# Order of the two token halves in the dense matmuls of the mixers and the output projection

## The chip, the cores and the metric

The kernel runs on one core of a Trainium2 chip. The metric is the device time of one execution in microseconds (us). The kernel before took 2098.59 us, the median of 3 runs (2098.47 to 2098.74). Names of the engines: PE is the tensor engine's matmul side and PEld its weight loads, DVE the vector engine, ACT the scalar engine, POOL the general-purpose engine, SP the engine that issues most transfers. A matmul's stationary operand is called its weights, the operand that is streamed its moving operand. All operands of the dense products are 32-bit floats in the engine's reduced form (fp32r), split by hand into a high and a low part.

## The reference

Two layers of an encoder are run over 576 token rows: 512 new rows of one stream and 64 rows of another, which has 256 cached rows. Everything is stored with features on the 128 partitions and the 576 tokens along the free axis. Per layer:

```python
h = rmsnorm(x)
a_q, a_k, ..., c_v, c_f = split(h @ w_in)         # one input projection for three mixers
o_a, o_b, o_c = sparse(...), stick_breaking(...), forgetting(...)
branch = einsum('btnw,nwd->btnd', stack(o_a, o_b, o_c), w_branch)
gate = sigmoid(h @ w_gate)                        # three gates of 1024 channels
x = x + sum_n(gate * branch) @ w_out
h = rmsnorm(x)
x = x + (silu(conv(h @ w_up)[:F]) * conv(h @ w_up)[F:]) @ w_down
```

The matrices are dense: 1024 in, 2816 for the channel mixer's inner width. The products with them are most of the arithmetic.

## The kernel before, in words

**One dense product.** `dense` (lines 1487 to 1503) makes one 128x576 output tile: for each of 8 slices `kk` of the inner dimension (4 for a branch projection, 11 for a down projection) it issues three terms, high weights by high rows, high weights by low rows, and low weights by high rows. Each term is two matmuls, one for each half of the tokens: half 0 is tokens 0 to 287, half 1 tokens 288 to 575. They use the same 128x128 weight tile, and each of the two loads it anew. So a slice is 6 matmuls of 288 columns, a unit of 8 slices 48. Half 0 goes to the last 288 columns of one bank of PSUM (the matmul output memory), half 1 to the first 288 of the next bank, so that the output is contiguous. The line of all these matmuls is 1499:

```python
for w_, r_, first, last in ((hi_w, rh, True, False), (hi_w, rl, False, False), (lo_w, rh, False, True)):
    for half in range(2):
        ins = pe.matmul(outs[half], w_, r_[:, kk, HALF * half:HALF * half + HALF], ...)
```

**Who calls it.** `project` and `project_half` make the input projections (first keys and index queries `U_KI`, `U_IQ`; `U_SMALL`; `U_Q`, `U_K` of mixers B, C, A) and the output projection `U_OUT`. Direct calls of `dense` make the second index query `iq1`, tiles 2 to 7 of each branch projection, the up projection (`up`, in a loop of the hardware) and the down projection. `gate_blocks` (line 1547) holds the same double loop for the gates, written out so that they fill the gaps between steps of the attention. `branch_first` (line 1558) does tiles 0 and 1 of a branch projection. `down_half` (line 2010) makes the very last tile one half after the other.

**What stands between.** `norm_sum` (line 1507) sums squares with two plain 32-bit matmuls (four records); `project_values` (lines 1593 and 1597) makes value rows with 512-column matmuls; five transposes of the small projection are line 1625; index scores are lines 1645 and 1649; attention logits, sums, transposes and value products are lines 1676 to 1740 and 1813 to 1894.

**Order and waits.** Weights arrive by transfers of 512 KB (line 340), ACT writes their high parts `wh` (line 481), DVE their low parts `wl` (line 853), four chunks of 512 columns ahead at most. PE waits for `low_done` at each chunk and for `dfree` at each output tile. The last matmul of a chunk counts `chunks` up, on which ACT (to reuse the slot) and DVE (to take the tile out of PSUM: lines 873, 875, 1008, 1333, 1335, 1372, 1398, 1445) wait. Both halves' matmuls of a slice stand ahead of that count.

Of the kernel before, what the change touches and what calls it, by code (L numbers as in the profile page):

```python
# [31 lines left out]
KD = D_MODEL // P  # L32
# [12 lines left out]
FH = FT // 2  # L45
# [11 lines left out]
U_KI, U_IQ, U_SMALL = 0, 1, 3  # L57
B, C, A = 0, 1, 2
U_Q = {B: 4, C: 28, A: 52}
# [5 lines left out]
U_UP = 76  # L65
U_DOWN = U_UP + 2 * FH
U_HALF = 2 * FH + 12
UNITS = U_UP + 2 * U_HALF
CHUNKS = 2 * UNITS
# [4 lines left out]
D_KI, D_IQ0, D_PASSED, D_SMALL = range(4)  # L74
D_Q = {B: 4, C: 37, A: 70}
# [61 lines left out]
def encoder(nc, xT, w, const, masks, par, ki_past, v_past, bc_k_past, bc_v_past, lf_past,  # L137
            y, o_ki, o_k, o_v, o_av, o_lf, o_conv):
    with ExitStack() as ctx:
        def sb(name, shape, dt=F32):  # L140
            return ctx.enter_context(nc.sbuf_tensor(name, shape, dt))

        def shared(*groups):

            made, size = [], 0
            for group in groups:
# [13 lines left out]
        xh = sb("xh", [P, KD, T], F32R)  # L160
        xl = sb("xl", [P, KD, T], F32R)

        q, k, v, g, _, oh, _, ol, ah, al = shared(
            [("q", [P, 4, T], F32), ("k", [P, 4, KEYS], F32), ("v", [P, 7, HEADS * HD], F32),
             ("g", [P, KD, T], F32)],
            [("over_q", [P, 4 * T], F32), ("oh", [P, 4, T], F32R), ("rest_of_k", [P, 4 * PAST], F32),
             ("ol", [P, 4, T], F32R)],
            [("ah", [P, FH, T], F32R), ("al", [P, FH, T], F32R)])
# [50 lines left out]
        dhalf = [[d[:, 512 - HALF:512], d[:, 512:512 + HALF]] for d in dbank]  # L219
# [3 lines left out]
        iq1_out = [ab[:, 2, 512 - HALF:512], ab[:, 3, 0:HALF]]  # L223
# [50 lines left out]
        def freed(l, d):  # L274

            return START + l * (D_USES // 2) + d // 2
# [1204 lines left out]

        @block.tensor
        def _(pe):
            def no_wait(kk):
                pass

            def dense(before, lo_wait, c0, outs, rh, rl, kks, begin=True, end=True, behind=no_wait):

                for n, kk in enumerate(kks):
                    c = c0 + n // 4  # L1490
                    if n % 4 == 0:

                        pe.wait_ge(low_done, before + c + 1)
                    lo_wait(kk)
                    a = (n % 4) * P
                    hi_w, lo_w = wh[:, c % SPLIT_SLOTS, a:a + P], wl[:, c % SPLIT_SLOTS, a:a + P]
                    for w_, r_, first, last in ((hi_w, rh, True, False), (hi_w, rl, False, False), (lo_w, rh, False, True)):
                        for half in range(2):
                            ins = pe.matmul(outs[half], w_, r_[:, kk, HALF * half:HALF * half + HALF],  # L1499
                                            start=first and n == 0 and begin, stop=last and n == len(kks) - 1 and end)  # L1500
                    if n % 4 == 3 or n == len(kks) - 1:
                        ins.then_inc(chunks, 1)
                    behind(kk)
# [17 lines left out]
                    wait_low(pe, l, r, kk)  # L1521
                return wait

            def project(l, u, d, wait=no_wait):
                pe.wait_ge(dfree[d % 2], freed(l, d))
                dense(l * CHUNKS, wait, 2 * u, dhalf[d % 2], xh, xl, range(KD))

            def project_half(l, u, d, b):

                if b == 0:  # L1530
                    pe.wait_ge(dfree[d % 2], freed(l, d))
                dense(l * CHUNKS, no_wait, 2 * u + b, dhalf[d % 2], xh, xl, range(4 * b, 4 * b + 4), b == 0, b == 1)

            def gate_blocks(l, m, h, blocks):

                d = gate_bank(m)
                for kk in blocks:
                    if kk == 0:
                        pe.wait_ge(dfree[d], freed(l, D_G[m] + 2 * h))
                    c, n = 2 * U_G[m] + 2 * h + kk // 4, kk % 4  # L1540
                    if n == 0:

                        pe.wait_ge(low_done, l * CHUNKS + c + 1)
                    hi_w, lo_w = wh[:, c % SPLIT_SLOTS, n * P:n * P + P], wl[:, c % SPLIT_SLOTS, n * P:n * P + P]
                    for w_, r_, first, last in ((hi_w, xh, True, False), (hi_w, xl, False, False), (lo_w, xh, False, True)):
                        for half in range(2):
                            ins = pe.matmul(dhalf[d][half], w_, r_[:, kk, HALF * half:HALF * half + HALF],  # L1547
                                            start=first and kk == 0, stop=last and kk == KD - 1)
                    if n == 3:
                        ins.then_inc(chunks, 1)  # L1550

            def branch_first(l, m):

                d, c = D_BR[m], 2 * U_BR[m]

                def products(j, kk, weights, heads, first=False, last=False):
                    for half in range(2):
                        ins = pe.matmul(dhalf[(d + j) % 2][half], weights[:, (c + j) % SPLIT_SLOTS, kk * P:kk * P + P],  # L1558
                                        heads[:, kk, HALF * half:HALF * half + HALF], start=first, stop=last)
                    return ins  # L1560

                def high_products(j, kk):
                    products(j, kk, wh, oh, first=kk == 0)
                    products(j, kk, wl, oh)

                def low_products(j):
                    for kk in range(4):
                        pe.wait_ge(ol_ready, l * 12 + 4 * m + kk + 1)
                        ins = products(j, kk, wh, ol, last=kk == 3)
                    ins.then_inc(chunks, 1)  # L1570

                pe.wait_ge(dfree[d % 2], freed(l, d))
                pe.wait_ge(low_done, l * CHUNKS + c + 1)
                for kk in range(4):
                    pe.wait_ge(oh_ready, l * 12 + 4 * m + kk + 1)
                    high_products(0, kk)
                pe.wait_ge(o_ready, l * 3 * PAIRS + PAIRS * m + PAIRS)
                pe.sem_inc(dfree[1 - gate_bank(m)], HEADS)
                pe.wait_ge(dfree[(d + 1) % 2], freed(l, d + 1))
                pe.wait_ge(low_done, l * CHUNKS + c + 2)  # L1580
                for kk in range(3):
                    high_products(1, kk)
                low_products(0)
                high_products(1, 3)
                low_products(1)
# [18 lines left out]
            for l in range(LAYERS):  # L1604
                project(l, U_KI, D_KI, xn_wait(l, 0))
                project(l, U_IQ, D_IQ0)
                if l == 0:
                    def first_sum(kk):
                        if kk == 1:
                            pe.wait_ge(s_const, 16)  # L1610
                            norm_sum(1)
                    dense(l * CHUNKS, no_wait, 2 * (U_IQ + 1), iq1_out, xh, xl, range(KD), behind=first_sum)
                else:
                    norm_sum(1 + 2 * l)
                    dense(l * CHUNKS, no_wait, 2 * (U_IQ + 1), iq1_out, xh, xl, range(KD))
                wait_taken(pe, l, D_KI)
                pe.sem_inc(dfree[D_PASSED % 2], 1)
                project(l, U_SMALL, D_SMALL)
                project_half(l, U_Q[B], D_Q[B], 0)

                wait_taken(pe, l, D_SMALL)
                pe.wait_ge(rstd_ready, 2 * l + 1)
# [39 lines left out]
                for m in (B, C, A):  # L1662
# [5 lines left out]
                    if m == B:  # L1668
# [100 lines left out]
                        for p in range(PAIRS):  # L1769
                            b = l * PAIRS + p  # L1770
# [198 lines left out]
                    for j in range(2, KD):  # L1969
                        d = D_BR[m] + j  # L1970
# [5 lines left out]

                def up(f, i, s, wait=no_wait):
                    pe.wait_ge(dfree[s], START + l * (D_USES // 2) + f * (D_HALF // 2) + i + D_UP // 2)
                    dense(l * CHUNKS + f * (2 * U_HALF) + 4 * i, wait, 2 * U_UP + 2 * s, dhalf[s], xh, xl, range(KD))

                for f in range(2):
                    if f == 0:
                        up(f, 0, 0, xn_wait(l, 2))
                        norm_sum(2 + 2 * l)
                        up(f, 0, 1)
                    with pe.Fori(1 - f, FH) as i:
                        for s in range(2):
                            up(f, i, s)
                    for j in range(KD):
                        d = D_DOWN + j  # L1990
                        if f and j == KD - 1 and l == LAYERS - 1:
                            break
                        def wait(kk):

                            if j == 0:
                                pe.wait_ge(al_ready, START + l * FT + f * FH + kk + 1)
                        pe.wait_ge(dfree[d % 2], freed(l, d) + f * (D_HALF // 2))
                        dense(l * CHUNKS + f * (2 * U_HALF), wait, 2 * U_DOWN + 3 * j, dhalf[d % 2], ah, al, range(FH))


            d, before, c0 = D_DOWN + KD - 1, (LAYERS - 1) * CHUNKS + 2 * U_HALF, 2 * U_DOWN + 3 * (KD - 1)
# [177 lines left out]
```

## Time and profile before

| what | value |
|---|---|
| median of 3 runs | 2098.59 us |
| the profiled execution's own time | 2098.73 us |
| its span, first to last instruction | 2096.9 us |
| mean granted clock of the tensor engine | 0.999 of full speed |
| matmul records | 15814 |
| PE busy, share of the span | 99% |
| DVE, ACT and POOL busy | 66%, 48% and 11% |
| bytes moved | 175.03 MB, 83 GB/s on average |

Busy time is the union of an engine's instruction records. Matmul records overlap, since one streams while the one before drains: a record of a 288-column matmul is some 292 ns long, while the next starts 130 ns or so after it. So what a matmul costs is read from starts, or from the chain of waits, where each piece lies behind the last one: "x48" with its time is the time by which 48 matmuls moved the chain forward. The chain is the work that ended last, followed back from the end. The span of 2096.9 us and the execution's own time differ by 1.8 us of start and end.

### The profile page before, as it was taken

Reading aid. Unit: us, or ns where it says so; the run is one execution under the profiler, and the core shown is the slowest. Engines: PE = TensorE matmul, PEld = TensorE weight load, DVE = VectorE, ACT = ScalarE, POOL = GpSimd, SP = SyncE. Lnnn points to the kernel's source line nnn. Section 1 sums busy time; section 2 is a strip of 40 time slices with the busy share of each in tenths; the row PEclk is TensorE's granted clock in tenths of the full one; section 3 lists DMA queues with packets and bytes.
Section 4 is the critical chain, followed back from the end, with each engine's and each line's share of the span. In section 5 each row is a group of like instructions: output and inputs, shape, how many; then the busy total and the mean of one; then the engine's idle time right before and its main releaser. Section 6 shows DMA issues by size and latency. Waiting matters only on the chain.

```text
span 2096.9 us, 39540 instructions
## 1 busy us (share of the span) xinstructions
PE 2079.0 (99%) x15814; PEld 1973.1 (94%) x15822; DVE 1393.5 (66%) x2612; ACT 1004.0 (48%) x1635; POOL 228.7 (11%) x162
## 2 busy tenths in 40 slices
PE   8999999999999999999999999999999999999998
PEld 8888988898999999999998989889989999999998
DVE  7658657878747763676465786588787377636753
ACT  6267315646626652444352772255565366424432
POOL 0023000000031110011310220000001301001112
PEclk9999999999999999999999999999999999999999
DMA  6231222121222223222232212221212222222222
GB/s 204 77 106 41 91 81 98 54 77 51 61 81 81 82 88 91 90 80 91 91 108 81 94 43 91 82 95 53 79 51 63 79 90 80 91 91 81 89 84 94
DMA packets 53763, 175.03 MB, mean 83 GB/s; under 512 B 6720, under 2 KB 11408, under 8 KB 53632
## 3 DMA queue, kind: packets, MB, share of 16 engines
q1 hardware_dynamic: 47168, 158.88, 24.5%
q0 software_dynamic: 2688, 9.95, 1.2%
q10 hardware_dynamic: 3776, 4.34, 0.7%
q8 instruction: 96, 1.57, 0.3%
q14 instruction: 35, 0.29, 0.0%
HBM read 160.25 MB, written 12.90 MB: 83 GB/s over the span
## 4 chain that ended last, share of the span: by engine, by line
PE 97%; DVE 2%; ACT 1%; issue 0%; DMA 0%; DVEq 0%; SPq 0%; ACTq 0%
PE d L1499 63%; PE d L1547 14%; PE ab L1593 4%; PE d L1880 2%; PE d L1558 2%; PE d L1889 2%; PE ab L1819 1%; PE ab L1831 1%; PE d L1597 1%; PE ab L1868 1%; PE ab L1499 1%; PE ab L1813 0%; PE ab L1645 0%; PE d L1736 0%; PE ab L1676 0%
## 5 line engine op out<-in xcount | busy, mean ns | idle before, releaser
L481 ACT ACTIVATE wh<-raw 128x512 fp32r<-128x512 f32 x548 | 345.1, 631 | 718.1 <-PE d L1499 564.7
L853 DVE TENSOR_TENSOR wl<-raw,wh 128x512 fp32r<-128x512 f32 x548 | 387.7, 710 | 284.7 <-ACT wh L481 275.9
L1499 PE MATMUL d<-xh,wh 128*128 128x288 f32 x2400 | 513.2, 295 | 6.8 <-DVE wl L851 6.8
L1499 PE MATMUL d<-xl,wh 128*128 128x288 f32 x2400 | 510.8, 294 | 0.0
L1499 PE MATMUL d<-xh,wl 128*128 128x288 f32 x2400 | 510.7, 293 | 0.0
L1499 PEld LDWEIGHTS d<-xh,wh 128*128 128x128 f32 x2400 | 383.2, 188 | 11.3 <-issue 10.1
L1499 PEld LDWEIGHTS d<-xl,wh 128*128 128x128 f32 x2400 | 383.1, 188 | 0.0
L1499 PEld LDWEIGHTS d<-xh,wl 128*128 128x128 f32 x2400 | 383.0, 188 | 0.0
L1547 PE MATMUL d<-xh,wh 128*128 128x288 f32 x768 | 173.5, 307 | 0.0
L1547 PE MATMUL d<-xh,wl 128*128 128x288 f32 x768 | 164.6, 295 | 0.0
L1547 PE MATMUL d<-xl,wh 128*128 128x288 f32 x768 | 164.2, 295 | 0.0
L1499 PE MATMUL d<-ah,wh 128*128 128x288 f32 x682 | 144.2, 292 | 0.0
L1499 PE MATMUL d<-al,wh 128*128 128x288 f32 x682 | 144.2, 292 | 0.0
L1499 PE MATMUL d<-ah,wl 128*128 128x288 f32 x682 | 144.2, 292 | 0.0
L434 POOL TENSOR_TENSOR al<-at,ah 128x576 f32 x44 | 63.6, 1446 | 644.2 <-ACT ah L780 644.2
L1547 PEld LDWEIGHTS d<-xh,wh 128*128 128x128 f32 x768 | 121.9, 189 | 11.6 <-issue 9.0
L1547 PEld LDWEIGHTS d<-xl,wh 128*128 128x128 f32 x768 | 123.2, 189 | 0.0
L1547 PEld LDWEIGHTS d<-xh,wl 128*128 128x128 f32 x768 | 123.0, 188 | 0.0
L1398 DVE TENSOR_TENSOR hb<-d,rstd 128x512 f32<-128x512 f32 x88 | 60.9, 692 | 78.2 <-PE d L1499 78.2
L1409 DVE SCALAR_TENSOR_TENSOR cv<-hb,pr,cv 128x578 f32<-128x578 f32 x88 | 72.3, 821 | 58.5 <-ACT cv L771 58.5
L1499 PEld LDWEIGHTS d<-al,wh 128*128 128x128 f32 x682 | 108.0, 187 | 0.0
L1499 PEld LDWEIGHTS d<-ah,wl 128*128 128x128 f32 x682 | 108.0, 187 | 0.0
(321 smaller groups left out, 3260.8 us busy)
## 6 DMA issues: line engine op xcount, KB each, us to landing
raw<-in_w SPq DMA_DIRECT2D x286, 512.0 KB, 3.5
out_o_k<-k POOLq DMA_DIRECT2D x4, 1152.0 KB, 7.7
out_o_v<-v POOLq DMA_DIRECT2D x4, 1024.0 KB, 8.8
x<-in_xT SPq DMA_DIRECT2D x8, 288.0 KB, 5.4
k<-in_bc_k_past ACTq DMA_DIRECT2D x4, 512.0 KB, 4.4
v<-in_bc_v_past ACTq DMA_DIRECT2D x4, 512.0 KB, 6.6
out_y<-z SPq DMA_DIRECT2D x4, 432.0 KB, 2.7
raw<-in_w SPq DMA_DIRECT2D x4, 256.0 KB, 5.8
```

The lines of the kernel that those rows point to most:

```text
L434: pool.tensor_tensor(al[:, bass.ds(i, 1), :].rearrange("p a n -> p (a n)"), at[:], ah[:, bass.ds(i, 1), :].rearrange("p a n -> p (a n)").b ...
L481: act.activation(wh[:, c % SPLIT_SLOTS, :], stored, ACT.Copy).then_inc(high_done, 1)
L853: dve.tensor_tensor(lows, stored, highs, ALU.subtract).then_inc(low_done, 1)
L1398: dve.tensor_tensor(hb[:, s, 2:514], hv[:, 0:512], rstd[:, 0:512], ALU.mult)
L1409: dve.scalar_tensor_tensor(cv[:, s, :], hb[:, s, 1:T + 3], pr[:, bass.ds(R_CW + CONV * row + 1, 1)], cv[:, s, :], ALU.mult, ALU.add).then_ ...
L1499: ins = pe.matmul(outs[half], w_, r_[:, kk, HALF * half:HALF * half + HALF], start=first and n == 0 and begin, stop=last and n == len(kks) ...
L1547: ins = pe.matmul(dhalf[d][half], w_, r_[:, kk, HALF * half:HALF * half + HALF], start=first and kk == 0, stop=last and kk == KD - 1)
L1558: ins = pe.matmul(dhalf[(d + j) % 2][half], weights[:, (c + j) % SPLIT_SLOTS, kk * P:kk * P + P], heads[:, kk, HALF * half:HALF * half + H ...
L1593: pe.matmul(o, x_[:, kk, t * P:t * P + P], w_[:, c % SPLIT_SLOTS, cols:cols + n], start=first and f_ and starts(t), stop=last and l_, skip ...
L1597: ins = pe.matmul(src(4), xp[:, kk, :], w_[:, c % SPLIT_SLOTS, cols:cols + n], start=first and f_ and starts(4), stop=last and l_, skip_gr ...
L1880: ins = pe.transpose(spare[:, o + n:o + n + P], w1[:, a + n:a + n + P], ident)
L1889: pe.matmul(spare[r, t * P:(t + 1) * P], val(2 * p + i, kt), w2[:, w:w + P], start=first, stop=kt == t, skip_group_check=True)
```

## The change

`dense`, `project` and `project_half` get an argument `halves`, which by default takes half 1 (tokens 288 to 575) first and then half 0. `gate_blocks` and `branch_first` take half 1 first as well. The old order stays in layer 0 for `iq1`, for `U_SMALL` and for the first half unit of mixer B's queries, and in both layers for the up and down projections. The last tile (line 2010) and all other matmuls stay as they are. No instruction is added or taken away.

```diff
+            EARLIER_FIRST, LATER_FIRST = (0, 1), (1, 0)
...
-            def dense(before, lo_wait, c0, outs, rh, rl, kks, begin=True, end=True, behind=no_wait):
+            def dense(before, lo_wait, c0, outs, rh, rl, kks, begin=True, end=True, behind=no_wait, halves=LATER_FIRST):
...
-                        for half in range(2):
+                        for half in halves:
...
-            def project(l, u, d, wait=no_wait):
+            def project(l, u, d, wait=no_wait, halves=LATER_FIRST):
...
-            def project_half(l, u, d, b):
+            def project_half(l, u, d, b, halves=LATER_FIRST):
...
@@ gate_blocks
-                        for half in range(2):
+                        for half in LATER_FIRST:
...
@@ branch_first
-                    for half in range(2):
+                    for half in LATER_FIRST:
...
-                    dense(l * CHUNKS, no_wait, 2 * (U_IQ + 1), iq1_out, xh, xl, range(KD), behind=first_sum)
+                    dense(l * CHUNKS, no_wait, 2 * (U_IQ + 1), iq1_out, xh, xl, range(KD), behind=first_sum, halves=EARLIER_FIRST)
...
-                project(l, U_SMALL, D_SMALL)
-                project_half(l, U_Q[B], D_Q[B], 0)
+                after_sum = EARLIER_FIRST if l == 0 else LATER_FIRST
+                project(l, U_SMALL, D_SMALL, halves=after_sum)
+                project_half(l, U_Q[B], D_Q[B], 0, after_sum)
...
@@ up, and the down projection
-                    dense(..., dhalf[s], xh, xl, range(KD))
+                    dense(..., dhalf[s], xh, xl, range(KD), halves=EARLIER_FIRST)
-                        dense(..., dhalf[d % 2], ah, al, range(FH))
+                        dense(..., dhalf[d % 2], ah, al, range(FH), halves=EARLIER_FIRST)
```

## Rows read from the trace of the kernel before

**Rows 1.** The page: busy times, granted clock by slice, engines of the chain.

```profile
PE 2079.0 (99%) x15814; PEld 1973.1 (94%) x15822; DVE 1393.5 (66%) x2612; ACT 1004.0 (48%) x1635; POOL 228.7 (11%) x162
...
PEclk9999999999999999999999999999999999999999
...
PE 97%; DVE 2%; ACT 1%; issue 0%; DMA 0%; DVEq 0%; SPq 0%; ACTq 0%
```

**Rows 2.** Waits: engine and line, awaited; us in total, times, longest.

```profile
ACT wh L481 <- PE d L1499: 564.7, 347, 5.8
...
PE d L1499 <- DVE wl L851: 6.8, 1, 6.8
```

**Rows 3.** Chain, long dense runs of layer 0: start us, us, what.

```profile
228.52 44.80 PE d L1499 x336
...
425.16 38.40 PE d L1499 x288
...
564.62 76.80 PE d L1499 x576
641.42 0.97 PE ab L1507 x4
642.39 418.08 PE d L1499 x3216
```

**Rows 4.** Timeline of PE, last tile: start us, us, instruction; half 0, then 1.

```profile
2078.00 0.29 PE L2010 MATMUL d<-ah,wh 128*128 128x288 f32 x1
...
2079.07 0.29 PE L2010 MATMUL d<-ah,wl 128*128 128x288 f32 x1
...
2082.79 0.30 PE L2010 MATMUL d<-ah,wh 128*128 128x288 f32 x1
...
2083.84 0.30 PE L2010 MATMUL d<-ah,wl 128*128 128x288 f32 x1
```

**Rows 5.** Chain, around the first sum of squares of each layer and the transposes.

```profile
24.04 0.97 PE ab L1507 x4
25.01 4.68 PE ab L1499 x36
...
39.05 0.42 PE ab L1625 x5
39.47 6.42 PE d L1499 x48
...
1039.93 20.54 PE d L1499 x158
1060.47 0.97 PE ab L1507 x4
1061.44 6.39 PE ab L1499 x48
```

**Rows 6.** Chain, pieces of projections, gates and first branch tiles, layer 0.

```profile
111.68 12.85 PE d L1499 x96
124.53 3.20 PE d L1547 x24
...
139.67 3.98 PE d L1547 x30
...
221.86 6.66 PE d L1558 x48
...
299.45 12.48 PE d L1499 x96
...
315.14 12.48 PE d L1499 x96
327.62 3.12 PE d L1547 x24
...
337.72 1.58 PE d L1547 x12
...
350.73 3.38 PE d L1547 x24
```

More of the change, by code:

```diff
@@ L1522, in xn_wait @@
                 return wait
-            def project(l, u, d, wait=no_wait):
+            def project(l, u, d, wait=no_wait, halves=LATER_FIRST):
                 pe.wait_ge(dfree[d % 2], freed(l, d))
-                dense(l * CHUNKS, wait, 2 * u, dhalf[d % 2], xh, xl, range(KD))
-            def project_half(l, u, d, b):
+                dense(l * CHUNKS, wait, 2 * u, dhalf[d % 2], xh, xl, range(KD), halves=halves)
+            def project_half(l, u, d, b, halves=LATER_FIRST):
                 if b == 0:
                     pe.wait_ge(dfree[d % 2], freed(l, d))
-                dense(l * CHUNKS, no_wait, 2 * u + b, dhalf[d % 2], xh, xl, range(4 * b, 4 * b + 4), b == 0, b == 1)
+                dense(l * CHUNKS, no_wait, 2 * u + b, dhalf[d % 2], xh, xl, range(4 * b, 4 * b + 4), b == 0, b == 1, halves=halves)
             def gate_blocks(l, m, h, blocks):
@@ L1978, in up @@
                     pe.wait_ge(dfree[s], START + l * (D_USES // 2) + f * (D_HALF // 2) + i + D_UP // 2)
-                    dense(l * CHUNKS + f * (2 * U_HALF) + 4 * i, wait, 2 * U_UP + 2 * s, dhalf[s], xh, xl, range(KD))
+                    dense(l * CHUNKS + f * (2 * U_HALF) + 4 * i, wait, 2 * U_UP + 2 * s, dhalf[s], xh, xl, range(KD), halves=EARLIER_FIRST)
                 for f in range(2):
@@ L1997, in _ @@
                         pe.wait_ge(dfree[d % 2], freed(l, d) + f * (D_HALF // 2))
-                        dense(l * CHUNKS + f * (2 * U_HALF), wait, 2 * U_DOWN + 3 * j, dhalf[d % 2], ah, al, range(FH))
+                        dense(l * CHUNKS + f * (2 * U_HALF), wait, 2 * U_DOWN + 3 * j, dhalf[d % 2], ah, al, range(FH), halves=EARLIER_FIRST)
             d, before, c0 = D_DOWN + KD - 1, (LAYERS - 1) * CHUNKS + 2 * U_HALF, 2 * U_DOWN + 3 * (KD - 1)
```

## The prediction

> **What bounds the kernel now.** I read the page first. PE is busy for 99% of the span at full granted clock, and the chain that ended last is PE for 97% [rows 1]. The waits say the same from the other side: ACT waits 564.7 us in total for matmuls of line 1499 to give weight slots back, while PE's longest wait for anybody is the single one of 6.8 us at the start, for the first low weights [rows 2]. DVE at 66% and ACT at 48% are followers [rows 1]. So nothing but the spacing of matmuls sets the time, and I turned to the chain, where spacing can be read: time of a piece divided by its count.
>
> The spacing isn't one number. The same matmul, line 1499, 288 columns, same shapes, advances the chain by 418.08/3216 = 130.0 ns in the up and down projections and by 76.80/576 = 133.3 ns in the run before, which holds the last branch tiles, the output projection and the first up unit. The runs of 336 and 288 give 44.80/336 = 133.3 and 38.40/288 = 133.3 ns [rows 3]. There are two paces, **fast** (130.0) and **slow** (133.3), 3.33 ns apart, each exact over hundreds of matmuls. Neither the clock (full in every slice), nor a wait, nor the code explains it, since the first up unit is slow and the next one, the same call, is fast.
>
> What separates them? Between these two up units stand the four records of a sum of squares [rows 3]. The same four records stand before the run at 25.01, which is fast (4.68/36 = 130.0), and behind the run at 1039.93, which is fast (20.54/158 = 130.0) and is followed by a slow one (6.39/48 = 133.1) [rows 5]. So the same four records lead from slow to fast once and from fast to slow once: what they carry over is some two-valued state, and they turn it round. Five transposes also lead from fast to slow (6.42/48 = 133.8) [rows 5]. And the state has to do with which half is streamed: where the last tile takes one half at a time, half 0 needs (2079.07 - 2078.00)/8 = 134 ns and half 1 (2083.84 - 2082.79)/8 = 131 ns, neither of them the 130.0 that the two make when they alternate well [rows 4]. My reading: there is a hidden alternation on PE from one matmul to the next, and the halves alternate too. In step they cost 260 ns a pair, out of step 266.7 ns. Taking the halves in the other order puts a stretch that is slow in step, and one that is fast out of step.
>
> **The change, part by part.** Instructions, bytes, semaphores and waits stay. The count that frees a chunk still hangs on the sixth matmul of its last slice, and DVE reads a tile only after both halves, so no consumer starts earlier or later within a unit. ACT's and DVE's work is hidden by PE as before; their cover shrinks by 2.5% at most where PE gets faster, against 564.7 us in which ACT only waits [rows 2]. That costs nothing. What is left is the number of edited matmuls at each pace, times 3.33 ns.
>
> Slow now, so they gain:
> - the long runs: 336 + 288 + 528 (576 less the first up unit, which keeps its order) = 1152 a layer; two layers, 2304 x 3.33 = 7.7 us [rows 3].
> - mixer B's keys 2 and 3: 12.85 against 12.48 for 96 [rows 6]; 0.37 x 2 = 0.7 us.
> - mixer A's last query unit, 48 a layer at 3.33: 0.3 us. The units of layer 1 right behind the sum of squares (`iq1`, small, half a query unit, 120) and the 48 behind the transposes in both layers: 216 x 3.33 = 0.7 us [rows 5].
> - the ten half units of mixer B's queries that stand between index scores: if each of 24 were wholly slow it would be 0.08, and the first matmuls behind another form are at neither pace, so 0.06 each: 0.6 us.
> - gates: 1152 a layer, 24 of which are fast (3.12) and the others slow: 3.20 for 24, 3.98 for 30, that is 0.08 too much in both [rows 6]. Groups behind another form look dearer (3.38), but most of that is the first matmul's entry, which stays; a group of 12 has 1.58, only 0.02 over 1.56 [rows 6]. Some 94 groups of 24 at 0.06: 5.6 us.
> - first branch tiles: 6.66 for 48 against 6.24 [rows 6], of which 48 x 3.33 = 0.16 is the pace and the rest the entry: 6 x 0.16 = 1.0 us.
>
> Together 16.6 us. Of the last three terms, 7.2 us, every group begins behind a matmul of another form and finds its step anew; the nearest rows say that such an entry can end in either pace (12.48 at 315.14 behind attention scores is fast, 3.20 is slow), so the bounds are 0 and 7.2 and I take three quarters, nearer to the whole because nearly all of these entries fall on the same side now: -1.8, leaving 14.8 us.
>
> Fast now, so they lose: mixer B's keys 0 and 1, mixer C's four key units and the first gate group behind them (12.48 for 96, twice, and 3.12 for 24 [rows 6], with B's first 96 at the same pace), 312 a layer, and the two first units of layer 1, 96, at the end of the run at 1039.93 [rows 5]. 720 x 3.33 = 2.4 us. Bounds: 2.4 and nothing, since what stands ahead of the keys (512-column matmuls of the values) might set the step by itself. I take the whole.
>
> The first two units of layer 0 run while PE still waits for x and for low parts; their order changes nothing that I can price, between -0.3 and +0.3 (96 at 3.33); taken as 0. Where the order changes back (output projection to first up unit), half 0 is taken twice in a row: a few ns, nothing.
>
> Sum: -14.8 + 2.4 = -12.4 us. The profiled execution's own time is 2098.73 (span 2096.9 and 1.8 around it), 0.14 above the median; so 2098.7 - 12.4 = 2086.3 us.
>
> **A rule against it.** The rows show spacings of 130.0 and 133.3 ns for one shape at one clock [rows 3]. The Trainium skill, "TensorE: Matmul & The Clock Gate", section "Back-to-back issue gap", gives the gap of a warm matmul as columns/2.4 plus 2.5 ns, which is an estimate of 122.5 ns for 288 columns in either order, and names as a further bound only the loads that go with them; by it the change would do nothing. The trace is above that figure at both paces and doesn't keep to one, so I hold the rule to be incomplete here, not the rows wrong.
>
> **The rivals.**
> *No effect (or a small loss).* The pace is chosen by how a run is entered, by its timing, and not by which half comes first: a stretch that was slow stays slow. For it: slow stretches follow upon quite different predecessors (transposes, scores, logits), and short groups drift into it. Against it: the same four records led to both paces [rows 3, 5], and the halves differ by themselves [rows 4]. It gives 2098.6; if the fast stretches fall slow besides, 720 x 3.33 makes it 2101.0, still within 0.2%. The rule above belongs here.
>
> *Slower: the up and down projections fall out of step.* They aren't edited, but their pace is inherited through the first up unit and the sum of squares. If the output projection in its new order hands over the opposite state, the sum of squares turns it to slow: 2 x (3216 - 96) - 66 = 6174 matmuls (the 96 are the next layer's first two units, the 66 are layer 1's last tile, which is line 2010's) x 3.33 = +20.6 us. With the gains above it ends at 2086.3 + 20.6 = 2106.9. It decides from one layer on: one layer costs 10.3, against 12.4 gained. For it: the state does pass through that sum, and turning it over is what it does [rows 3, 5]. Against: the first up unit keeps its order, so it should find itself in the same step as now, whatever the units before it did with theirs.
>
> **How the numbers follow.** Halves set the pace and up and down keep theirs: 0.74, forecast 2086.3, own range 2081.5 to 2092 (all gains and no loss is 2098.7 - 16.6 = 2082.1; no gain on gates, query halves and first branch tiles is 2091.7). No effect or a small loss: 0.14. Slower by up and down: 0.12. The range has to reach to no effect, as the forecast's own holds less than 8 in 10: 2081.5 to 2099.5. It leaves out the slower rival and a little at both ends. What this kernel's measurement can tell from no change is about 0.2%, 4.2 us. Faster by more: 0.74; within: 0.14; slower by more: 0.12.
>
> **What would show it.** In the chain of the changed kernel: the run with the output projection at 130.0 ns up to the first up unit, and that unit (48) alone still slow; the runs of 336 and 288 at 43.7 and 37.4 us; groups of 24 gate matmuls at 3.12; mixer C's keys at 12.8 for 96 and no longer 12.48; up and down unchanged at 418.1 for 3216. If the runs of 336 and 288 stay at 44.80 and 38.40, the order of the halves has nothing to do with the pace. If the run of 3216 takes 429, the slower rival holds. PE's waits should stay at next to nothing, and the last tile's two spacings as they are.

## The result, and the profile after

The changed kernel took 2116.28 us, the median of 6 runs (2110.19 to 2121.22), the kernel before 2098.53 us (6 runs, 2097.89 to 2100.96). The ratio is 1.0081, with a 95% interval of 1.0066 to 1.0097: slower by 17.75 us, where the forecast said faster by 12 us. The six runs aren't one cloud: three lie at 2110.2 to 2111.6 and three at 2121.0 to 2121.2, some 10 us apart, and the median lies between them. The execution in the profile is one of the latter, 2120.99 us with a span of 2119.1.

The page of the changed kernel (busy times, granted clock, engines of the chain), to be held against [rows 1]:

```profile
PE 2102.6 (99%) x15822; PEld 1995.7 (94%) x15822; DVE 1386.5 (65%) x2612; ACT 1003.9 (47%) x1635; POOL 228.7 (11%) x162
...
PEclk9999999999999999999999999999999999999999
...
PE 97%; DVE 2%; ACT 1%; issue 0%; DMA 0%; DVEq 0%; SPq 0%; ACTq 0%
```

Its waits, which answer to [rows 2]:

```profile
ACT wh L481 <- PE d L1501: 598.5, 348, 5.8
...
PE d L1501 <- DVE wl L851: 6.8, 1, 6.8
```

PE is still the whole chain at a full clock, its one wait is the same 6.8 us, and ACT waits 33.8 us longer for weight slots. So nobody holds PE up: it takes longer for the same matmuls. (Both traces hold 15822 weight loads. The 8 matmul records fewer in the trace of before are missing records.) (Line 1499 of before is 1501 here, 1507 is 1509, 1547 is 1549, 1558 is 1560.) The chain of the changed kernel shows which ones, against [rows 3, 5, 6] (start us, us, what):

```profile
6.81 15.04 PE d L1501 x96
...
24.40 4.79 PE ab L1501 x36
29.19 9.60 PE d L1501 x72
...
95.86 12.78 PE d L1501 x96
...
111.71 12.85 PE d L1501 x96
124.56 3.20 PE d L1549 x24
...
228.53 44.80 PE d L1501 x336
...
299.35 12.78 PE d L1501 x96
...
315.34 12.78 PE d L1501 x96
328.11 3.20 PE d L1549 x24
...
425.70 38.40 PE d L1501 x288
...
565.17 76.78 PE d L1501 x576
...
642.92 428.77 PE d L1501 x3216
...
1615.01 76.78 PE d L1501 x576
1691.79 0.97 PE ab L1509 x4
1692.76 407.19 PE d L1501 x3054
```

Three readings. First, **no edited stretch that was slow became fast**: 44.80, 38.40, 76.78 for 576 (it was 76.80), 12.85 and 3.20 are where they were. Second, the fast edited ones fell slow: mixer B's first keys (the run at 95.86) and mixer C's keys from 12.48 to 12.78, the gates behind C's keys from 3.12 to 3.20. Third, and this is the result, the up and down projections, which weren't edited, went from 130.0 to 428.77/3216 = 133.3 ns. The chain of the kernel before, at its start and in layer 1:

```profile
6.83 15.61 PE d L1499 x96
...
29.68 9.36 PE d L1499 x72
...
1602.98 76.80 PE d L1499 x576
...
1680.74 397.02 PE d L1499 x3054
```

The account of the two profiled executions, from the starts of these pieces: ahead of layer 0's long run 642.92 - 642.39 = +0.53; that run +10.69; from its end to layer 1's long run (1692.76 - 1071.69) - (1680.74 - 1060.47) = +0.80; that run +10.17. Together 22.19 us of the spans' 22.2. (1071.69 is the start of the sum of squares behind the run, 642.92 + 428.77.) One layer's up and down at the slow pace cost just what separates the two kinds of run, so 2110.8 is taken to be one layer slow and 2121 both; the experiments below test it.

### The profile page after: what moved, and what is told of

It reads as the page before. It is cut to its first block, busy times and chain, and to the rows that moved or that the text cites. A ratio compares the mean times of both kernels' runs of the same rounds, so it can differ in the third digit from the quotient of the medians.

```text
span 2119.1 us, 39548 instructions
## 1 busy us (share of the span) xinstructions
PE 2102.6 (99%) x15822; PEld 1995.7 (94%) x15822; DVE 1386.5 (65%) x2612; ACT 1003.9 (47%) x1635; POOL 228.7 (11%) x162
## 4 chain that ended last, share of the span: by engine, by line
PE 97%; DVE 2%; ACT 1%; issue 0%; DMA 0%; DVEq 0%; SPq 0%; ACTq 0%
PE d L1501 64%; PE d L1549 14%; PE ab L1595 4%; PE d L1883 2%; PE d L1560 2%; PE d L1892 2%; PE ab L1822 1%; PE ab L1834 1%; PE d L1599 1%; PE ab L1871 1%; PE ab L1501 1%; PE ab L1816 1%; PE ab L1648 0%; PE d L1739 0%; PE ab L1679 0%; PE ab L1689 0%
```

## What the starts show: a late one in every fourth

The chain gives a mean only. I took each matmul's start from the trace and wrote down the distance to the next, in ns, ahead of layer 0's second sum of squares (the four records of `norm_sum` that stand ahead of the long run) and behind it. The last number ahead of the bar is the distance from the last matmul to the sum, the first behind it the distance from the first matmul behind the sum to the second:

```
before, sum at 641.26:  140 131 131 132 140 131 130 132 140 131 131 131 | 348 126 132 128 132 128   fast
after,  sum at 641.78:  130 132 140 131 131 131 140 131 131 132 140 131 | 348 132 132 132 130 132   slow
```

So neither pace is one spacing. The fast one alternates 132 and 128. The slow one has period four, 131, 132, 140 and 131 or so: **every fourth matmul starts 9 ns late**, and 9/4 ns or so of the 3.3 between the paces is that. Where the halves alternate, the 140 follows a matmul of half 0, in either order of the halves (each late start among the 624 matmuls ahead of the second sum, in both layers of 14 profiled executions). What differs between the two kernels ahead of the sum is which matmul it follows: the fourth from last before, the second from last after. The timeline shows the same in pairs; of the kernel before, PE ahead of the sum at 641.26 (start us, us, instruction):

```profile
640.73 0.43 PE L1499 MATMUL d<-xl,wh 128*128 128x288 f32 x2
641.00 0.42 PE L1499 MATMUL d<-xh,wl 128*128 128x288 f32 x2
```

and of the changed kernel:

```profile
641.25 0.43 PE L1501 MATMUL d<-xl,wh 128*128 128x288 f32 x2
641.51 0.43 PE L1501 MATMUL d<-xh,wl 128*128 128x288 f32 x2
641.78 1.13 PE L1509 MATMUL ab<-sumsq,cf 128*128 128x288 f32 x4
```

The last two pairs took 0.27 and 0.26 us before, 0.26 and 0.27 after: the late start sits in the last pair but one, or in the last.

The last tile shows a period of four too, though it takes one half at a time: the distances repeat as 132, 132, 133, 136 ns or so for half 0 and as 131, 131, 130, 135 ns or so for half 1. So alone, half 1 has a late start as well, a smaller one.

**Theory P (place):** a sum of squares leads to the fast pace if the late start follows the fourth matmul from its end, to the slow one if it follows the second. **Rivals:** the order of the halves sets the pace by itself (my prediction); the output projection's new order hands over the wrong state (the slower rival's reason); the order must agree between the run ahead of the sum and the one behind it. (The texts below, written ahead of each run, call theory P theory D, and theory E that only the order counts. Their e9 is "all branches later" of experiment 4, their e11 the second kernel of experiment 6.)

## The experiments

A ratio with its interval is to runs of the kernel before on the same chip.

**1. Only the mixers, and only the output projection.** The first is the change with the output projection in its old order, the second the kernel before with that edit alone.

```diff
-                    project(l, U_OUT + j, D_OUT + j, ...)
+                    project(l, U_OUT + j, D_OUT + j, ..., halves=EARLIER_FIRST)   # mixers only
+                    project(l, U_OUT + j, D_OUT + j, ..., halves=LATER_FIRST)     # output projection only
```

> The change without its part in the output projection: those 384 matmuls a layer take half 0 first again. Theory A (handed on): up and down take their pace from the stretch before them; with the output projection in its old order they are handed what they were before and run at 130.0 ns, so the time is near 2098.6 + 2.4 = 2101. Theory B (the new order has the slow pace only, and any edit ahead of up and down can shift them into it): up and down stay slow in one layer or both, 2111 or 2121. Rival C (it is the timing at the moment of entry): several times, differing between executions by 10 us.

> The kernel before with half 1 first in the output projection alone. Theory A: up and down are handed the wrong step by it: 2109 or 2119 (10.3 us a layer). Theory B: the output projection is slow in either order (76.8 us for 576), and what up and down do is open: 2098.6 if the sum of squares still leads out of slow. Rival C: 10 us apart between executions.

Mixers only: 2110.90 us (10 runs), ratio 1.0050 [1.0026, 1.0073], now in three kinds: four at 2100.2 to 2101.6, four at 2110.7 to 2111.4, two at 2120.8 and 2121.1. Output projection only: 2098.99, 0.9999 [0.9989, 1.0009]. Its chain:

```profile
564.67 76.76 PE d L1501 x576
641.42 0.97 PE ab L1509 x4
642.39 418.08 PE d L1501 x3216
```

384 of these 576 matmuls now have half 1 first, and the run takes 76.76 in place of 76.80. So the order doesn't set the pace of this stretch, and the output projection hands nothing wrong on. The harm comes from the mixers, and it differs between executions, as rival C of the expectations has it: one program, on one chip, has three times.

**2. The other order in up and down, and everywhere.** On the kernel before: `halves=LATER_FIRST` for the up and down projections; then for every dense product.

> The kernel before with half 1 first in the up and down projections alone, everything else as before. If half 1 first can't hold the fast pace (theory B), the 3120 and 3054 matmuls run at 133.3 ns: 2098.6 + 20.6 = 2119. If the order only turns the step over (theory A), they are slow as well, for another reason: 2119; then mixing orders in the next kernel tells the two apart. If neither, 2098.6.

> Every dense product takes half 1 first, up and down too (the last tile as before). Theory A: a mirror image of the kernel before, in which up and down are handed the same relation and could be fast: near 2098 to 2101. Theory B: no stretch at all is fast: 2121 in every execution, without the spread between executions that the change has. Rival C: 10 us apart between executions.

2120.27 us, 1.0099 [1.0082, 1.0115], the long run at 428.76; and 2121.40, 1.0105 [1.0088, 1.0122], at 428.78. Equal orders on both sides of the sum don't help, which ends the last rival. With half 1 ahead everywhere, the late starts follow the third or fifth matmul from the end, and both paces ahead of a sum led to slow. Only the very first units, behind the start of the kernel, ran at 129 and 131 in turn. So half 1 first can be fast; no other long stretch in that order was.

**3. Moving the late start by two.** The first up unit's first pair of matmuls is issued again ahead of itself, once or twice, in each layer; the next pair starts the accumulation anew, so its result is overwritten. Nothing else moves, and the sum of squares meets a pattern that is two matmuls, or four, further on.

```diff
-for w_, r_, first, last in ((hi_w, rh, True, False), ...):
+for w_, r_, first, last in ((hi_w, rh, True, None),) * (again if n == 0 else 0) + ((hi_w, rh, True, False), ...):
...
-                        up(f, 0, 0, xn_wait(l, 2))
+                        up(f, 0, 0, xn_wait(l, 2), again=1)
```

> The kernel before with one pair of matmuls (the first term of the first up unit, both halves) issued twice in each layer: 2 more matmuls, 0.27 us a layer. Theory D: in the slow pace one start in four is 9 ns late, and what the sum of squares turns into is set by where in the four it comes: late start 4 before it, fast; 2 before it, slow. Two more matmuls shift that place by two: up and down slow in both layers, 2098.6 + 0.5 + 20.6 = 2119.7. Theory E (only the order of the halves counts): 2099.1.

> The same with the pair issued three times: 4 more matmuls a layer, 1.07 us in both. Theory D: a whole four, so the late start is again 4 before the sum, and up and down stay fast: 2099.7. If extra matmuls as such spoil the pace: 2120.

> The changed kernel with the pair issued twice. In its profiled execution the late start stood 2 before the sum in both layers. Theory D: executions (layers) that were slow become fast and the other way round: the profiled kind becomes 2121 + 0.5 - 20.6 = 2101, and the kind with one slow layer stays near 2111. Theory E: 2110 to 2121 as before.

Two more on the kernel before: 2120.34 us, 1.0103 [1.0087, 1.0120], with this chain:

```profile
564.31 77.07 PE d L1499 x578
641.38 0.97 PE ab L1507 x4
642.35 428.80 PE d L1499 x3216
```

Four more: 2100.18, 1.0006 [0.9996, 1.0015]:

```profile
565.02 77.33 PE d L1499 x580
642.35 0.97 PE ab L1507 x4
643.32 418.08 PE d L1499 x3216
```

**Two matmuls a layer, 0.27 us of work, cost 21 us, four cost one.** Theory P gives that; a theory of the order or of the amount of work doesn't. In the gaps the late start follows the second matmul from the end in the first, the fourth in the second.

Two more on the changed kernel missed: 2116.46, 1.0076 [1.0050, 1.0101] (2110.71, 2112.19, 2120.72, 2121.70), where both layers were to mend. In its profile the late start follows the second matmul again, though two were added to a kernel in which it had followed the second. The trace says why. Behind the entry of mixer A's branch projection the first 140 came after the 6th matmul, in both layers; in the profiled execution of the changed kernel it had come after the 16th. That is ten apart, two more than two whole periods, so without the added pair the late start would have stood on the fourth place, and with it on the second. The execution fits theory P; what differs is the place that it was handed, from one execution to the next.

**4. Where the place comes from.** The last point ahead of the sum where anything but dense matmuls stands is the entry of mixer A's branch projection, behind attention's value products. On the kernel before: half 1 first in all branch projections; then in mixer A's alone; and on the mixers-only kernel the opposite, everything but the branch projections.

```diff
-                    for half in range(2):
+                    for half in (LATER_FIRST if m == A else EARLIER_FIRST):
...
-                        dense(l * CHUNKS, no_wait, 2 * U_BR[m] + j, ...)
+                        dense(l * CHUNKS, no_wait, 2 * U_BR[m] + j, ..., halves=LATER_FIRST if m == A else EARLIER_FIRST)
```

> The kernel before with half 1 first in the branch projections alone (first tiles and tiles 2 to 7), 288 matmuls a layer and mixer before the output projection. Theory D with the late start's place being drawn where such a group is entered with half 1: the draw is taken at the last branch projection and handed through the output projection, so executions differ: about 2099, 2109 and 2119. If the draw comes from the gates and projections earlier on, every execution is near 2099.

> The mirror of the last: half 1 first in gates, query, key and first projections, half 0 first in the branch projections and the output projection. If the place is drawn at the entry of the last branch projection and that entry with half 0 is as settled as in the kernel before, up and down are fast in every execution: 2098.6 + 2.4 less 0.6 of the start = 2100.4, spread under 1 us. If what comes before it matters, 2100 to 2121 with steps of 10.

> The kernel before with half 1 first in mixer A's branch projection alone, the last of the three, 192 matmuls a layer. Theory D: the place that the sum meets is set at this one entry, so all of e9's loss is here: 2119. If the earlier two branch projections (B, C) bring it about, 2098.6.

The first of these texts missed: no spread, and slow all the same. All branches later: 2118.96 us (2118.70 to 2119.52), 1.0095 [1.0078, 1.0112]. Mixer A's alone: 2119.88 (2119.63 to 2120.41), 1.0100 [1.0083, 1.0116], with this chain:

```profile
564.03 76.78 PE d L1501 x576
640.81 0.97 PE ab L1509 x4
641.78 428.80 PE d L1501 x3216
```

Everything but the branches: 2100.11 (2099.24 to 2101.05), 1.0005 [0.9995, 1.0015]. So **the 192 matmuls of one branch projection in each layer decide over 6174 of up and down**, though the run that begins with them takes 76.8 in either order. The gaps behind the entry say how:

```
half 0 first: 239 131 132 129 133 132 ...          first 140 after the 13th         -> 4th from the end at the sum
half 1 first: 237 126 128 133 133 132 132 130 132 131 131 140   (after the 12th)    -> 2nd from the end at the sum
```

With half 0 first it came after the 13th in all 20 entries (10 profiled executions, two layers), with half 1 first in the branches or in mixer A's alone after the 12th in all 6. With gates, queries and keys in the new order too, it came after the 16th (both layers of the changed kernel, one of the kernel with every dense product reordered) or after the 6th (the other layer of that one, both of mixers only and of two more on the changed kernel): there the place is open at the entry, hence the several kinds of run. The entry of mixer C's branch, some 140 us earlier, had the same number as mixer A's each of these 8 times, so what draws it lies further ahead. Pooled over the changed kernel, mixers only and two more on the changed kernel, 20 runs show 4 with no layer slow, 9 with one and 7 with both. A draw of even odds for each layer would give such numbers, but three kernels are mixed in them, and all 4 with no layer slow are of mixers only.

**5. Mending it.** Theory P says that what half 1 first does in the branches, two matmuls undo; and that the changed kernel is whole again with its branch projections alone in the old order.

> The kernel of e9 (half 1 first in the branch projections alone, 2119.0 in all its executions, late start 2 before the sum) with the pair of the first up unit issued twice. Theory D: the late start comes 4 before the sum, up and down are fast in both layers: 2119.0 + 0.5 - 20.6 = 2098.9. If the order of the halves had done something to up and down by another way, 2119.5.

> The changed kernel with half 0 first in the branch projections alone; gates, queries, keys, first units and output projection keep the new order. Theory D with the place settled at the entry of the last branch projection: always fast, near 2100.4, spread under 2 us, though 10 of its stretches keep the new order. If the output projection's new order matters once the rest is new as well: 2110 or 2121.

Branches later plus the repeated pair: 2099.24 us, 1.0001 [0.9991, 1.0010]. **The very edit that cost the kernel before 21 us gives 20 back here:**

```profile
564.67 77.04 PE d L1501 x578
641.71 0.97 PE ab L1509 x4
642.68 418.08 PE d L1501 x3216
```

The change without its branch part: 2100.28 (2099.80 to 2101.28, ten runs of one kind), 1.0004 [0.9994, 1.0014]:

```profile
564.96 76.76 PE d L1501 x576
641.71 0.97 PE ab L1509 x4
642.68 418.39 PE d L1501 x3216
```

The 0.31 over 418.08 are the 96 matmuls of layer 1's first two units at the end of this piece, half 1 first and slow: 96 x 3.33 ns = 0.32.

**6. Can anything else lead to fast?** Three kernels are the one before with idle matmuls ahead of output projection units (their results are overwritten). The first has thirteen kinds, plain, reduced and half precision, mostly short; the second one to four plain 32-bit matmuls into one bank from one place; the third pairs of the sum of squares' own form, into two banks from two places, and one pair each with one of these differences alone.

> The kernel before with idle matmuls ahead of output projection units, whose results are overwritten: plain 32-bit ones of 32, 128 and 256 columns, bf16 and fp32r ones, one to four of them. The pace of each 48 behind them is read. If any odd insertion turned the step, half of the kinds would give 130.0 ns; under theory D it depends on kind and place, and some kinds will lead from slow to fast. The time itself, some us up or down, says nothing.

> The kernel before with idle plain 32-bit matmuls ahead of output projection units, among them two of 288 columns, which is what a sum of squares is, three times in a row. Theory D: with the late start 4 before it the first such pair leads to the fast pace (48 in 6.24 us), the next one from fast to slow, as the real sum does at the start of layer 1. Then it is the form of the group, and no property of the sum's place in the kernel. If none leads to fast, something else at that place does. The time itself says nothing.

> The kernel before with idle sums of the real one's form ahead of output projection units: two plain 32-bit matmuls of 288 columns, in two banks and from two places (both as the real sum's halves), or with one of these differences alone. e11's, in one bank and from one place, never led to fast. If bank and place of the halves are what the real sum has and they had not, the first such pair, met with the late start 4 before it, gives 130.0 ns for the 48 behind it. The time says nothing.

They took 2102.53, 2119.86 and 2127.14 us, one run each. None of the 27 idle groups of the first two kernels led to fast, though 11 of them met the late start on its fourth place, the pair at 590.45 of the second kernel among them. The second kernel's expectation missed: two matmuls of the sum's width aren't enough. In the third, the real form did (line 1981 is the idle pair):

```profile
590.60 0.97 PE d L1981 x4
591.58 12.48 PE d L1499 x96
604.06 0.97 PE d L1981 x4
605.03 6.38 PE d L1499 x48
611.41 0.97 PE d L1981 x4
612.38 12.80 PE d L1499 x96
```

The first idle sum meets the late start on the fourth place: fast, 12.48 for 96. The second meets the fast pace: slow. The third meets slow with the late start on the second place: still slow. A pair with two banks but one source, in layer 1 at 1643.80, met the fourth place and stayed slow (12.78 for 96), so the second source seems to be needed; each of the two is a single case. Whether two sources would do in one bank stays open, as that pair met the second place. All three cases of theory P stand here within 21 us of one kernel. By estimate it isn't a way to gain: an idle sum takes 0.97 us and some 0.22 more (the first gap behind it is 348 ns, not 130), the 576 matmuls have at most 576 x 3.33 ns = 1.9 to give, and the real sum then meets the fast pace and leads up and down to slow.

## Why the prediction was wrong

I counted over all profiled executions, 17 with four sums of squares each. Where the late start followed the fourth matmul from the end (26 sums) the pace behind was 130.0 ns each time; where it followed the second (20 sums), 133.3 each time. Where the fast pace with half 0 first met a sum (6) it turned slow. The other 16, with half 1 first ahead or no steady pattern, led to slow but for two at the start of the kernel. So the rule is shown for a steady pattern with half 0 first.

By the steps of the prediction:

- **Two paces, 130.0 and 133.3, at full clock, with nobody waiting, and a state handed over by the sum of squares.** Right, and each run confirmed it. That the state is two-valued was wrong: it is a place in a period of four. The sum turned fast to slow each time it met it (7 sums), but slow to fast only from one place.
- **"Taking the halves in the other order puts a stretch that is slow in step."** This is the step that failed. It made all 16.6 us of gains, and of the 7.7 us forecast for the long runs the rows show 76.80 - 76.78 = 0.02 us a layer and nothing for the runs of 336 and 288. The evidence for it was half 0 alone at 134 and half 1 alone at 131 ns [rows 4]; the halves do differ, and the late start does keep to half 0 where they alternate, but it keeps to it in either order. What the runs showed in its place: a stretch takes its pace from the way it is entered, and the long unedited one from the place of the late start that it is handed.
- **Fast stretches lose, 720 x 3.33 = 2.4 us.** Right in these two executions: 3 x 0.30 + 0.08 = 0.98 us in each layer, and 0.3 at the end of the long run, 2.3 together. But more than half of it isn't surely the edit's. Mixer B's first keys were fast in all 22 passes with half 0 first (11 profiled executions, two layers) and slow in all 12 with half 1 first; there the order at the entry does decide. Mixer C's keys were slow in all 12 with half 1 first, and also in 7 of the 22 with their old order, for example in the kernel with only up and down reordered:

```profile
299.09 12.78 PE d L1501 x96
315.07 12.80 PE d L1501 x96
```

- **The start, priced at nothing between -0.3 and +0.3.** The piece took 15.61 - 15.04 = 0.57 us less, but that isn't shown to be the order's: with the old order it took from 14.74 us (first kernel of experiment 6) to 15.75 (four more) in other profiled executions. The layer 0 units behind the first sum, which keep their order, lost 4.79 - 4.68 = 0.11 for 36 [rows 5] and 9.60 - 9.36 = 0.24 for 72; "four more", whose edit lies far behind them, has 4.80 and 9.60 too. With these and the 2 x 0.98 the chain ahead of the two long runs comes to +1.74, where it shows 0.53 + 0.80 = 1.33; short groups make up the rest.
- **The slower rival, 6174 x 3.33 = +20.6 us.** The size was right, and so was half of the mechanism, that up and down inherit their pace through the first up unit and the sum: 10.69 + 10.17 less the 0.3 that belongs to the losses is 20.6, and one layer 10.3, which the kinds of run show. Its cause was wrong: the output projection's new order alone left 2098.99 us, and it is the entry of the last branch projection that sets what is handed over (2119.88 with mixer A's alone). With its own assumption that the gains come too it was put at 2106.9; with no gains, 2098.7 + 2.4 + 20.6 = 2121.7 stands against 2121.0.
- **"Against: the first up unit keeps its order, so it should find itself in the same step as now."** This is why the slower rival had only 0.12, and it was wrong. The unit does find the same pace, slow, but not the same place in it. A mean over 576 can't show that: both kernels have 76.8.
- **No effect, or a small loss, 2101.0** is what the change gives without its branch part: 2100.28.

By the rule of the Trainium skill, "TensorE: Matmul & The Clock Gate", section "Back-to-back issue gap", the change would do nothing, and for the slow stretches that came out. But the two paces lie 6 and 9% over the 122.5 ns estimated from it; the page gives that figure for an isolated matmul and says that in a stream of loads and matmuls both set the spacing, and it has no two paces for one shape.

**What stays open.** Why a start in four is 9 ns late, and why behind half 0 where the halves alternate, isn't known; no run looked into PSUM's banks or the loads of weights by themselves. Nor is it known what draws the place anew in each execution of the changed kernel: the gaps at the entries of mixer C's and A's branches differ between executions, and what made them differ isn't known. That 2110.8 is one slow layer is worked out from sizes, since no profile fell on such a run. No version faster than the kernel before was found.

## What to carry to other kernels

When one engine is the whole chain and nothing waits, divide time by count in the chain for each run of equal matmuls: two values for one shape, each exact over hundreds, point to a state and not to noise, and a long run can inherit its value from what stands ahead. Before a reordering, ask not only which matmuls are edited but which unedited ones lie behind them, look at single gaps as well as means, and try an issue or two added ahead of the handover: if two matmuls cost as much as the whole change, the cost lies in the handover and not in what was edited. Before a loss is put down to an edit, see whether unedited executions have it too, as mixer C's keys did. And time several executions: one profile of the mixers-only kernel, at 2100.46 us, would have called it harmless.

## What the runs showed of the hardware that was not expected

- Equal 288-column matmuls at a full granted clock have two paces, 132 and 128 ns in turn or 131, 132, 140, 131, and keep to either over more than 3000. One half alone has a period of four as well (132, 132, 133, 136 and 131, 131, 130, 135).
- The same two matmuls added in each layer, 0.27 us of work, moved the kernel before from 2098.97 to 2120.34 us and the one with later branches from 2118.96 to 2099.24.
- One program can draw its phase anew in each execution: three times some 10 us apart, at a mean granted clock of 0.999 in each profile.
- A pair of plain 32-bit matmuls of the sum's form can lead from the slow pace to the fast one; with one source, tried once on the same place, it did not.
